# Narrow feed-forward blocks: one 512-column matmul for both operand parts, and the last layer's norm factor applied behind PSUM

**Profile.** One profiled execution on the slowest core, in us unless ns is written; L12 is line 12 of the kernel. 1 busy time (PEld: TensorE's weight loads), 2 busy tenths in 40 slices (PEclk: granted clock), 3 DMA queues, 4 the chain that ended last, 5 costly groups with the idle time before them and its releaser, 6 DMA issues. The chain is left out here.

```text
span 2461.2 us, 35950 instructions
## 1 busy us (share of the span) xinstructions
PE 2343.2 (95%) x14500; PEld 2072.0 (84%) x14500; DVE 1482.9 (60%) x2351; ACT 911.7 (37%) x1461; POOL 1358.7 (55%) x688
## 2 busy tenths in 40 slices
PE   7999998899899999999999998889989999999998
PEld 5887888677688778898788886789989999999998
DVE  8999896666569997969963145563234212564421
ACT  4222224345442222242222234444444444544443
POOL 3565554122235555544554452268868886466986
PEclk9999999999999999999999998999999999999999
DMA  6655452111125554525533322135535564344554
GB/s 272 215 187 184 153 178 75 65 56 61 43 69 219 184 180 161 175 93 195 181 109 92 96 82 69 65 133 181 180 114 204 181 191 146 101 145 148 192 181 135
DMA packets 97364, 350.09 MB, mean 142 GB/s; under 512 B 10928, under 2 KB 10928, under 8 KB 96816
## 3 DMA queue, kind: packets, MB, share of 16 engines
q1 hardware_dynamic: 97200, 347.81, 41.8%
HBM read 346.71 MB, written 1.05 MB: 141 GB/s over the span
## 5 line engine op out<-in xcount | busy, mean ns | idle before, releaser
L656 POOL TENSOR_TENSOR w_lo<-w_raw,w_hi 128x1024 fp32r<-128x1024 f32 (+3 forms) x684 | 1358.5, 2006 | 1085.5 <-ACT w_hi L676 1084.6
L1354 PE MATMUL psum<-u_hi,w_hi 128*128 128x256 f32 (+1 forms) x2912 | 978.3, 336 | 16.6 <-DVE sq L1158 5.1
L1358 PE MATMUL psum<-u_lo,w_hi 128*128 128x256 f32 (+1 forms) x2912 | 951.2, 327 | 3.0 <-DVE u_lo L1050 3.0
L1355 PE MATMUL psum<-u_hi,w_lo 128*128 128x256 f32 (+1 forms) x2912 | 950.0, 326 | 0.0
L676 ACT ACTIVATE w_hi<-w_raw 128x1024 fp32r<-128x1024 f32 (+1 forms) x522 | 533.2, 1032 | 420.1 <-PE psum L1358 347.1
L1354 PEld LDWEIGHTS psum<-u_hi,w_hi 128*128 128x128 f32 x2912 | 558.5, 192 | 97.7 <-DVE sq L1158 24.0
L1358 PEld LDWEIGHTS psum<-u_lo,w_hi 128*128 128x128 f32 x2912 | 557.7, 192 | 51.6 <-DVE u_lo L1050 5.3
L1355 PEld LDWEIGHTS psum<-u_hi,w_lo 128*128 128x128 f32 x2912 | 558.7, 192 | 43.6 <-issue 2.9
L1354 PE MATMUL psum<-gu_hi,w_hi 128*128 128x256 f32 (+1 forms) x1188 | 379.3, 319 | 0.0
L1355 PE MATMUL psum<-gu_hi,w_lo 128*128 128x256 f32 (+1 forms) x1188 | 378.1, 318 | 0.0
L1358 PE MATMUL psum<-gu_lo,w_hi 128*128 128x256 f32 (+1 forms) x1188 | 378.1, 318 | 0.0
(11 more groups left out here) (147 smaller groups left out, 1964.1 us busy)
## 6 DMA issues: line engine op xcount, KB each, us to landing
w_raw<-in_ffn_in SPq DMA_DIRECT2D x264, 512.0 KB, 3.6
w_raw<-in_ffn_out SPq DMA_DIRECT2D x96, 448.0 KB, 3.4
ada_hi<-in_ada_w SPq DMA_DIRECT2D x48, 512.0 KB, 3.6
ada_lo<-in_ada_w SPq DMA_DIRECT2D x48, 512.0 KB, 3.5
w_raw<-in_ffn_out SPq DMA_DIRECT2D x48, 512.0 KB, 3.5
ada_out<-in_ada_w SPq DMA_DIRECT2D x32, 512.0 KB, 4.4
w_raw<-in_b_qkv SPq DMA_DIRECT2D x30, 512.0 KB, 3.5
w_raw<-in_da_in SPq DMA_DIRECT2D x24, 512.0 KB, 3.5
```

The costliest lines, as they stand in the source:

```text
L656: last = pool.tensor_tensor(w_lo[:, slot, w], w_raw[:, slot, w], w_hi[:, slot, w].bitcast(F32), ALU.subtract)
L1354: mm(out, w_hi[:, slot, w], x_hi, start=start and n == 0, stop=False)
L1355: mm(out, w_lo[:, slot, w], x_hi, start=False, stop=False)
L1358: last = mm(out, w_hi[:, slot, w], x_lo, start=False, stop=stop and n == len(ks) - 1)
```

**Starting point.**

| what | before |
|---|---|
| time, median of 3 runs | 2464.56 us (2462.93 to 2469.82) |
| the profiled execution's own time | 2463.02 us |
| span of the profile | 2461.2 us |
| mean granted PE clock | 0.988 |
| PE busy | 2343.2 us (95%) |
| POOL busy | 1358.7 us (55%) |
| DVE busy | 1482.9 us (60%) |
| ACT busy | 911.7 us (37%) |

**Task.**

```python
def swiglu_2(x, w_gate, w_up, w_down):
    return (jax.nn.silu(x @ w_gate) * (x @ w_up)) @ w_down

def hybrid_layer(x, ...):
    x = x + 0.5 * swiglu_2(rmsnorm_2(x, norm_ffn1), ffn1_gate, ffn1_up, ffn1_down)
    h = rmsnorm_2(x, norm_mix)
    ...
    x = x + merged @ w_out
    x = x + 0.5 * swiglu_2(rmsnorm_2(x, norm_ffn2), ffn2_gate, ffn2_up, ffn2_down)
    return x

def rmsnorm_2(x, g):
    xf = x.astype(f32)
    y = xf * lax.rsqrt(jnp.mean(xf * xf, axis=-1, keepdims=True) + EPS)
    return (y * g.astype(f32)).astype(x.dtype)
```

**Patch.** In narrow feed-forward blocks (`wide`) the high and the low operand part lie in one tile (`u_both`, `gu_both`), and one matmul multiplies the high weights by both: its first 256 columns of the bank (`MAIN`) take high times high, the other 256 (`SIDE`) high times low. A second matmul adds low weights times the high operand to `SIDE`. On leaving the bank, ACT copies `SIDE` to SBUF and DVE adds it to `MAIN` (in the last layer's outputs DVE adds both to the residual, one after the other). In the last layer's feed-forward blocks (`raw`) the operand is the residual times the norm's gain, without the norm's factor over tokens; the factor multiplies the gate and up banks afterwards, in two DVE instructions per pair. `h_sum` then comes behind the first four tiles. In layer 1's narrow block the residual's gate moves from the piece into the later multiply.

```diff
+    u_both = take("u_both", [2, CH, TOK], F32R)
+    u_hi, u_lo = u_both[:, 0, :, :], u_both[:, 1, :, :]
...
+    MAIN, SIDE = slice(0, SEQ), slice(SEQ, 2 * SEQ)
...
         def u_high(nb, p, tok, c):
 
-            act.wait_ge(v1_ready, u_count(nb, p, c))
+            if nb["raw"]:
+                act.wait_ge(h_ready, CH * (nb["np"] + p) + c + 1)
+                scalar.activation(u_hi[:, c, tok], h[:, c, tok], ACT.Identity, scale=plain_gain(nb, c)).then_inc(uhi_ready, 1)
+                return
+            act.wait_ge(v1_ready, v_count(nb, p, c))
...
+        def piece_side(b, i):
+
+            act.wait_ge(*piece_end(b, i))
+            if i >= 2:
+                act.wait_ge(y_evac, b["pc"] + i - 1)
+            scalar.activation(y_side(i), psum[:, b["pieces"][i][2], SIDE], ACT.Copy).then_inc(ylow_ready, 1)
...
                 tile_done(gate)
+                if b["wide"]:
+                    scalar.activation(gate_side(m), psum[:, pair_bank(m), SIDE], ACT.Copy).then_inc(low_ready, 1)
+                    refill(gate)
+                    if b["raw"]:
+                        act.wait_ge(gate_scaled, FCH * b["rn"] + m + 1)
+                    else:
+                        act.wait_ge(joined, 2 * (FCH * b["wn"] + m) + 1)
+                    scalar.activation(s_up[:, j, tok], s_up[:, j, tok], ACT.Silu).then_inc(silu_ready, 1)
+                    tile_done(up)
+                    if m >= 2:
+                        act.wait_ge(g_ready, FCH * f + m - 2 + 1 + PAIR0)
+                    scalar.activation(up_side(m), psum[:, pair_bank(m) + 1, SIDE], ACT.Copy).then_inc(low_ready, 1)
+                    refill(up)
+                    continue
...
+            if nb["raw"]:
+                last = vec.scalar_tensor_tensor(out=u_lo[:, c, tok], in0=h[:, c, tok], scalar=plain_gain(nb, c),
+                                                in1=u_hi[:, c, tok].bitcast(F32), op0=ALU.mult, op1=ALU.subtract)
...
                         residual_add(b, p, tok, c)
+                        if nb.get("raw") and c:
+                            u_low(nb, p, tok, c - 1)
...
+                if b["wide"]:
+                    gate_out, n = psum[:, pair_bank(m), MAIN], 2 * (FCH * b["wn"] + m)
+                    dve.wait_ge(low_ready, n + 1)
+                    dve.wait_ge(gu_ready, FCH * f + m - 2 + 1 + PAIR0)
+                    vec.tensor_tensor(gate_out if b["raw"] else s_up[:, j, tok], gate_out, gate_side(m), ALU.add)\
+                       .then_inc(joined, 1)
+                    if b["raw"]:
+                        if m == 0:
+                            dve.wait_ge(rstd_h_ready, b["np"] + 1)
+                        dve.wait_ge(joined, n + 1)
+                        vec.tensor_tensor(s_up[:, j, tok], gate_out, rstd[:, tok], ALU.mult).then_inc(gate_scaled, 1)
+                    dve.wait_ge(low_ready, n + 2)
+                    vec.tensor_tensor(up_out, up_out, up_side(m), ALU.add).then_inc(joined, 1)
+                    dve.wait_ge(joined, n + 2)
+                    if b["raw"]:
+                        vec.tensor_tensor(up_out, up_out, rstd[:, tok], ALU.mult).then_inc(up_scaled, 1)
+                        dve.wait_ge(up_scaled, FCH * b["rn"] + m + 1)
...
+                    if b["wide"]:
+                        vec.scalar_tensor_tensor(out=h[:, j, tok], in0=psum[:, bank, MAIN], scalar=weight,
+                                                 in1=h[:, j, tok], op0=ALU.mult, op1=ALU.add).then_inc(h_half, 1)
+                        dve.wait_ge(h_half, CH * b["rn"] + j + 1)
...
+        def wide_blocks(slot, bank, both, ks, first=0, start=True, stop=True, ready=None):
+
+            out = psum[:, bank, :].rearrange("p (a b) -> p a b", a=2)
+            for n, k in enumerate(ks):
+                if ready is not None:
+                    ready(k)
+                w = slice((first + n) * 128, (first + n + 1) * 128)
+                x = both(k)
+                mm(out, w_hi[:, slot, w], x, start=start and n == 0, stop=False)
+                last = mm(psum[:, bank, SIDE], w_lo[:, slot, w], x[:, 0, :], start=False, stop=stop and n == len(ks) - 1)
+            return last
...
+            if before is not None and before["layer"] is None and b["raw"]:
+                for a, e in ((0, 2), (2, 4)):
+                    for k in range(CH):
+                        for t, bank, _ in tiles[a:e]:
+                            last = run(0, t, bank, [k])
+                            if k == CH - 1:
+                                last.then_inc(tile_used, 1)
+                return
...
+                if b["raw"]:
+                    h_sum(b, 0, LAT)
...
-                h_sum(BLOCKS[b["n"] + 1] if b["n"] + 1 < len(BLOCKS) else END, 0)
-                keep_clock(PVB)
+                nb = BLOCKS[b["n"] + 1] if b["n"] + 1 < len(BLOCKS) else END
+                if not nb.get("raw"):
+                    h_sum(nb, 0)
+                    keep_clock(PVB)
```

More of the change, by code:

```diff
@@ L81, in sub_blocks @@
              "np": norms - 2, "up": norms, "rp": sums, "gp": gated, "pc": pieces, "split": tok_out == FULL,
+             "raw": layer is None and kind == "ffn", "wide": tok_in == LAT and kind == "ffn",
+             "wn": sum(x["wide"] for x in out),
+             "vp": sum(len(halves(x["tok"])) for x in out if not x["raw"]), "rn": sum(x["raw"] for x in out),
              "pieces": out_pieces(kind, tok_out)}
@@ L340, in build @@
     take, _ = region(U0)
-    u_hi, u_lo = take("u_hi", [CH, TOK], F32R), take("u_lo", [CH, TOK], F32R)
+    u_both = take("u_both", [2, CH, TOK], F32R)
+    u_hi, u_lo = u_both[:, 0, :, :], u_both[:, 1, :, :]
     take, _ = region(U0)
@@ L346, in build @@
     take, _ = region(GU0)
-    gu_hi, gu_lo = take("gu_hi", [FCH, TOK], F32R), take("gu_lo", [FCH, TOK], F32R)
+    gu_both = take("gu_both", [2, FCH, TOK], F32R)
+    gu_hi, gu_lo = gu_both[:, 0, :, :], gu_both[:, 1, :, :]
     take, _ = region(GU0 + 4 * TOK * 4)
@@ L431, in build @@
     v1_ready, uhi_ready, ulo_ready = sem("v1_ready"), sem("uhi_ready"), sem("ulo_ready")
+    low_ready, joined, h_half = sem("low_ready"), sem("joined"), sem("h_half")
+    ylow_ready = sem("ylow_ready")
+    gate_scaled, up_scaled = sem("gate_scaled"), sem("up_scaled")
     silu_ready, g_ready, ghi_ready, gu_ready = sem("silu_ready"), sem("g_ready"), sem("ghi_ready"), sem("gu_ready")
@@ L474, in other, with v_count, plain_gain @@
         return slice(0, CTX) if tok == LAT else LAT
+    def v_count(b, p, c):
+        return 2 * c + p + 1 if b["n"] == 0 else CH * (b["vp"] + p) + c + 1
+    def plain_gain(b, c):
+        g = COL["norm2"] + b["part"] * CH + c
+        return col[:, g:g + 1]
     def shift_of(b, m, c):
@@ L478, in shift_of, with gate_side, up_side, y_side @@
         return mcol[:, m % 2, n:n + 1]
+    MAIN, SIDE = slice(0, SEQ), slice(SEQ, 2 * SEQ)
+    def gate_side(m):
+        return sq[:, m % 2, MAIN]
+    def up_side(m):
+        return h[:, m % 2, 0:CTX]
+    def y_side(i):
+        return sq[:, i % 2, MAIN]
     def sq_of(c, tok):
@@ L722, in rstd_h @@
             act.wait_ge(hss_ready, nb["np"] + p + 1)
-            rstd_of(psum[:, RSTD, tok], psum[:, SUMS, tok], 1.0 / D, rstd_h_ready, log=rstd[:, tok])
+            total, kept = psum[:, RSTD, tok], rstd[:, tok]
+            out, log = (kept, total) if nb.get("raw") else (total, kept)
+            rstd_of(out, psum[:, SUMS, tok], 1.0 / D, rstd_h_ready, log=log)
         def rstd_y(b, p, tok):
@@ L758, in first_norm @@
                 heads_to(min(c + 2, 5))
+        def piece_side(b, i):
[3 more added lines that the diff above has]
+            scalar.activation(y_side(i), psum[:, b["pieces"][i][2], SIDE], ACT.Copy).then_inc(ylow_ready, 1)
         def piece_square(b, i):
-            _, tok, bank = b["pieces"][i]
+            j, tok, bank = b["pieces"][i]
             act.wait_ge(*piece_end(b, i))
@@ L765, in piece_square @@
                 act.wait_ge(yacc_ready, b["pc"] + i - 1)
+            if b["wide"]:
+                act.wait_ge(y_evac, b["pc"] + i + 1)
+                scalar.activation(sq[:, i % 2, tok], y[:, j, tok], ACT.Square).then_inc(ysq_ready, 1)
+                return
             scalar.activation(sq[:, i % 2, tok], psum[:, bank, tok], ACT.Square).then_inc(ysq_ready, 1)
@@ L783, in transition @@
                     for c in range(CH):
+                        if nb.get("raw"):
+                            u_high(nb, p, tok, c)
                         square(nb, p, tok, c)
@@ L788, in transition @@
                     at("m")
+                if nb.get("raw"):
+                    heads_to(t0 + 5)
                 rstd_h(nb, p, tok)
                 if nb["n"] < len(BLOCKS):
-                    for c in range(CH):
+                    for c in range(CH if not nb["raw"] else 0):
                         u_high(nb, p, tok, c)
@@ L834, in output @@
                     if b["layer"] is not None and p == len(parts) - 1:
+                        if b["wide"]:
```

(61 more changed lines are left out.)

**After the run.** Change in run time: +3.0%.

The changed kernel takes 2539.22 us (median of four runs, 2536.82 to 2541.01) against 2464.45 us: a ratio of 1.0296, 95% interval 1.0283 to 1.0308, about 75 us slower.

A forecast was written before the change was run, and what follows sets the result against it. TensorE was taken to bound the three narrow feed-forward blocks; 21 us from matmuls plus 5 and 7 from passages, less 2 at block ends, made 31 us saved and 2,434 us predicted, range 2,423 to 2,448.

The forecast's parts named there:

- Inside the body three bank pairs hide them: Feed-forward bodies: the added ScalarE copy, VectorE adds per bank and last-layer multiplies per pair cost no time there.
- VectorE should stay near half busy: Narrow feed-forward blocks: VectorE, 29% busy before, stays near half busy with the added work, so GpSimd's falling behind is unlikely.
- The rival: VectorE's added work slows GpSimd's low-weight instructions to 3.1 us on 204 tiles: some 45 us more, about 2,497 us; slower 0.04.
- TensorE's saving: Three narrow feed-forward blocks: 360 ns to 346 per weight block, 1,584 blocks, about 21 us, if two strips stream like one.
- The passages: Ways into the last layer's two feed-forward blocks: the factor behind PSUM saves 5 us at the first, 7 at the second.
- block end: Three narrow block ends: the added copies, adds and multiplies lengthen the tail by 0.5 to 1 us each, 2 us in all.

**Why the prediction was wrong.**

**The main cause.** The change was forecast to take the kernel to 2,434 us, and it took 2539.22. In the last layer's feed-forward bodies, the cast and the subtraction that split the product of SiLU and up have all their operands in SBUF, and where GpSimd's subtraction of a weight tile is already running they do not finish before it does: 2.11 and 2.50 us in the changed kernel, against 0.42 us each once the product lies in PSUM. With the five PSUM operations that joins and factor make it, VectorE needs 6.7 us of work and 0.9 us of hand-overs per pair of gate and up tiles, 7.60 us, where TensorE needs 5.65. With that one value moved to PSUM the kernel took 2446.99 us, and with GpSimd's instructions halved 2452.34 us, instead of 2539.22: two cuts at the same hold from its two sides, 92 and 87 us. The Trainium skill, page "SBUF — State Buffer", section "Who interferes with whom", states the rule: a VectorE instruction with two SBUF inputs contends with a GpSimd instruction that reads SBUF, a cast can when it runs in a two-port mode, the loser waits for the whole instruction, and an instruction with at most one SBUF input outside those modes does not contend. The traces agree: the subtraction takes 2.50 us with two SBUF inputs, 1.40 us beside half-size GpSimd instructions, and 0.42 us with one of the two inputs in PSUM. The cast is held too, 2.11 us from SBUF against 0.42 us from PSUM; in which mode it runs, no run here shows.

**Neither part does it alone.** With the 512-column matmuls and joins but no factor the kernel took 2452.37 us; with the factor but three 256-column matmuls in the last layer (layer 1's narrow block as changed) 2454.39 us. In each of these VectorE has about 4.1 us of work per pair of 5.65 or 5.76 us. Together the added operations fill the slack. VectorE's two held operations then run beside GpSimd's two instructions (4.76 us), and only behind them comes the chain of join, multiply, SiLU and weight rounding for which GpSimd waits (2.84 us): 7.60 us a pair. Whether ScalarE's order, with the rounding behind the SiLU, is needed for that stayed open: moving the roundings ahead of the SiLU left GpSimd waiting 3.11 us for them and the kernel at 2545.13 us.

**The step that failed** is "Inside the body three bank pairs hide them", with "VectorE should stay near half busy". That is, one or two adds per bank and two multiplies per pair were to vanish in VectorE's free time, 71% of the stretch. In the changed kernel VectorE was 88% busy in that body, and GpSimd and TensorE waited in one ring with it. The step took the operations that were already there at their mean, and the 29% is a mean in which single instructions already differed by a factor of five. Timeline of VectorE and of GpSimd in the kernel before, the same subtraction in two successive pairs:

```profile
1742.88 0.43 DVE L1163 TENSOR_TENSOR gu_lo<-sq,gu_hi 128x256 fp32r<-128x256 f32 x1
...
1748.64 2.31 DVE L1163 TENSOR_TENSOR gu_lo<-sq,gu_hi 128x256 fp32r<-128x256 f32 x1
...
1740.30 2.40 POOL L656 TENSOR_TENSOR w_lo<-w_raw,w_hi 128x1024 fp32r<-128x1024 f32 x1 [0.49 <-ACT w_hi L676]
1742.90 2.66 POOL L656 TENSOR_TENSOR w_lo<-w_raw,w_hi 128x1024 fp32r<-128x1024 f32 x1 [0.21 <-ACT w_hi L676]
1746.06 4.62 POOL L656 TENSOR_TENSOR w_lo<-w_raw,w_hi 128x1024 fp32r<-128x1024 f32 x2 [0.49 <-ACT w_hi L676]
```

In these rows the one that starts second waits. At 1742.88 VectorE began 0.02 us ahead, kept its 0.43 us, and GpSimd's instruction took 2.66 us instead of 2.40. At 1748.64 GpSimd's second instruction was running (its two fill 1746.06 to 1750.68), and VectorE's subtraction took 2.31 us. So which of the two starts first decides what the same operation costs. In the changed kernel's first last-layer body all 22 casts were held, the shortest taking 1.75 us.

Spare time there was not free time. What VectorE can take on is limited by how long its held operations may become, 4.6 us a pair, and not by what they took on average, 1.0 and 0.8 us.

**The rival had the right pair of engines and the wrong direction.** I feared that VectorE would slow GpSimd's subtraction of a weight tile to 3.1 us. In the changed kernel it kept 2.40 us, and GpSimd idled 40 of 100 us; it was GpSimd that held VectorE.

**TensorE's saving was right in kind and short in size.** I took 360 ns to 346 per weight block, 21 us in all, under the condition that two strips stream like one. In the changed kernel most stretches without waits measured 353 ns, which over 1,584 blocks is about 11 us. With the product in PSUM, layer 1's narrow block ran at 347 ns and the last layer's two at 353, about 14 us in all. Laying both strips side by side left it at 353 ns and the kernel at 2446.50 us, so the strips are not the reason. The 346 of the forecast is reached in places, with the same matmuls; why not everywhere stays open.

**The passages.** The factor behind PSUM was to save 5 us on the way into the last layer's first feed-forward block and 7 us on the way into its second. With the hold taken away (product in PSUM) the first passage and its block are 10.1 us shorter than before (198.02 against 208.16 us, from the sum over partitions ahead of it to the one behind it). The matmuls explain about 3.5 of them, so passage and block end gave about 6.6. The second, from the mixer's last residual addition to the sum behind the block, takes 192.40 us against 197.28; less the matmuls, passage and block end gave about 1.4 us. There TensorE starts its first weight matmul at 2243.73, ahead of that last addition at 2243.93, but then runs out of low weights and waits 2.46 us for them; GpSimd's timeline in that kernel:

```profile
2261.25 2.34 POOL L687 TENSOR_TENSOR w_lo<-w_raw,w_hi 128x1024 fp32r<-128x1024 f32 x1 [7.32 <-ACT w_hi L707]
```

GpSimd idles 7.32 us for a rounding that ScalarE does only after the factor, a table load and the first SiLU.

**What is left of the forecast without the hold.** With the product in PSUM the kernel takes 2446.99 us, 19 us (0.7%) less than the kernel before, measured beside it at 2465.96; 31 us were forecast. Between the two profiled executions the gain is 16.9 us. Of the 14 us that they fall short, about 7 lie at the matmuls and about 4 at passages and block ends. The other 3.5 lie in stretches for which nothing was forecast: 1.7 us ahead of layer 1's narrow block, and 1.8 us in the last layer's mixer (231.46 against 229.66 us).

**What to carry to other kernels.**

Before adding work to VectorE beside a busy GpSimd, look at the spread of its SBUF-only instructions, not at its busy share: price each at the length of GpSimd's instruction, and see whether the sum still fits the period. If it doesn't, keep one operand in PSUM, or cut GpSimd's instructions; here either took about 3.5% off the changed kernel (2539 us to 2447 or 2452), though that left it only 0.7% or less below the kernel before. And where the waits name an engine that is not slow, follow the ring round to the operation whose duration differs from the same operation elsewhere in the trace.

**What was not expected of the hardware.**

- A 512-column fp32r matmul starts 226 ns after another of its kind. Where 512 and 256 columns alternate, the two together take 353 ns in some stretches and 347 ns in others of the same program (58 weight blocks in 20.49 and in 20.11 us), at the same granted clock of 1.00. In one strip in place of two it was 353 ns.
- Between VectorE and GpSimd the instruction that started second waited: VectorE's subtraction took 2.31 us when it started behind GpSimd's, and GpSimd's took 2.66 us instead of 2.40 when it started 0.02 us behind VectorE's.
- Halving GpSimd's subtraction of 128 x 1024 into two of 128 x 512 took it from 2.40 us to two of 1.36 us, 13% more work for GpSimd, and made the kernel 87 us faster.
